# Copying the roots of a pair of heads to all rows through DRAM instead of by identity products

## What was changed

The 8 columns of roots (128 x 8, f32) go to DRAM in transposed order (E4 on SP), and a new item, E4b, two steps later, copies them from there to 64 rows for each head, into the half of `ea` that held the squares. E5 comes 18 steps after the end of the pair, not 14; it takes no PSUM bank, reads both factors from SBUF, and writes into the ring of four buffers of keys and values (`kst`), from which the branch is stored. The list of due items is kept sorted, and items are forced out by a rule that looks at each of them.

```diff
--- before.py
+++ after.py
@@ -325,25 +325,29 @@
     end_prologue = len(order)
     prev, chain = None, []
 
+    def flush(due):
+        for c in [c for c in chain if due(c)]:
+            order.append(c[1])
+            chain.remove(c)
+
     def values():
         order.append(("V", prev))
         for c in chain:
             c[0] -= 1
-        while chain and chain[0][0] <= 0:
-            order.append(chain.pop(0)[1])
+        flush(lambda c: c[0] <= 0)
         if prev.last:
 
-            while prev.h % 2 == 0 and chain and 4 * chain[0][1][1] + chain[0][1][2] <= 4 * prev.j + prev.h // 2 - 2:
-                order.append(chain.pop(0)[1])
-            if prev.h % 2:
-
-                while chain and chain[0][1][0] not in ("E4", "E5"):
-                    order.append(chain.pop(0)[1])
+            if prev.h % 2 == 0:
+                flush(lambda c: 4 * c[1][1] + c[1][2] <= 4 * prev.j + prev.h // 2 - 2)
+            else:
+
+                flush(lambda c: c[1][0] not in ("E4", "E4b", "E5"))
             order.append(("E0", prev.j, prev.h))
             if prev.h % 2:
                 a = (prev.j, prev.h // 2)
                 chain.extend([n, (kind,) + a] for n, kind in
-                             ((2, "E1"), (4, "E2"), (6, "E2b"), (10, "E3"), (12, "E4"), (14, "E5")))
+                             ((2, "E1"), (4, "E2"), (6, "E2b"), (10, "E3"), (12, "E4"), (14, "E4b"), (18, "E5")))
+                chain.sort(key=lambda c: c[0])
 
     periods = plan_periods([len(steps[j]) for j in SLOTS])
     for j in SLOTS:
@@ -438,6 +442,7 @@
     hres = nc.dram_tensor("hres", [NSLOT * CH, D], F32).ap()
     sumd = nc.dram_tensor("sumd", [2, 2, 1024], F32).ap()
     recd = nc.dram_tensor("recd", [2, 1024], F32).ap()
+    rootd = nc.dram_tensor("rootd", [2, 8, 128], F32).ap()
 
     def sb(name, shape, dt):
         return es.enter_context(nc.sbuf_tensor("sb_" + name, list(shape), dt))
@@ -512,7 +517,6 @@
     bmr = [sb("bmr%d" % i, [128, 512], F32) for i in range(2)]
     ea2 = [sb("ea%d" % i, [128, 2 * CH], F32) for i in range(2)]
     er = sb("er", [128, 2 * CH], F32)
-    odst2 = [ea[:, CH:CH + CH // 2].bitcast(BF16) for ea in ea2]
     esc = sb("esc", [128, 16], F32)
     erc = sb("erc", [128, 8], F32)
     memTb = merged[:, :, 0:256]
@@ -539,7 +543,7 @@
     TGNO = {item: i for i, item in enumerate(TGKEYS)}
     MGKEYS = list(numbered(("y", "z2")))
     MGNO = {item: i for i, item in enumerate(MGKEYS)}
-    KST = list(numbered(("k", "v")))
+    KST = list(numbered(("k", "v", "E5")))
     KNO = {key: i for i, key in enumerate(KST)}
 
 
@@ -665,7 +669,7 @@
     for i in range(4):
         S["qx", i] = es.enter_context(nc.semaphore("dma_qx%d" % i))
         N["qx", i] = Tally(16)
-    for n in ("gb", "const", "csmall", "mem", "sum0", "sum1", "sumc", "rec", "recb", "xst", "xt", "od", "odt"):
+    for n in ("gb", "const", "csmall", "mem", "sum0", "sum1", "sumc", "rec", "recb", "root", "rootb", "xst", "xt", "odt"):
         S[n] = es.enter_context(nc.semaphore("dma_" + n))
         N[n] = Tally(16)
 
@@ -813,16 +817,6 @@
                 for qb in range(4):
                     ins = e.matmul(ps[:, k * 512 + 2 * qb:k * 512 + 2 * qb + 2], lhsT=ea[:, CH + qb * 128:CH + (qb + 1) * 128],
                                    rhs=blk[:, :], start=True, stop=True)
-                ins.then_inc(pe, 1)
-                nPE.mark(item)
-            elif kind == "E5":
-                e.wait_ge(pool, nPOOL[("E4",) + item[1:]])
-                k = take(item, i)
-                for qb in range(4):
-                    for hl in range(2):
-                        ins = e.matmul(ps[64 * hl:64 * hl + 64, k * 512 + qb * 128:k * 512 + (qb + 1) * 128],
-                                       lhsT=erc[:, 2 * qb + hl:2 * qb + hl + 1].to_broadcast([128, 64]),
-                                       rhs=identf[:, :], start=True, stop=True, tile_position=(0, 64 * hl))
                 ins.then_inc(pe, 1)
                 nPE.mark(item)
             elif kind == "mb":
@@ -1067,9 +1061,9 @@
                 ea = ea2[h // 2 % 2]
                 if h % 2 == 0:
                     if h >= 4:
-                        e.wait_ge(S["od"], N["od"][j, h // 2 - 2])
+                        e.wait_ge(dve, nDVE["read", ("E5", j, h // 2 - 2)])
                     elif j:
-                        e.wait_ge(S["od"], N["od"][j - 1, h // 2 + 2])
+                        e.wait_ge(dve, nDVE["read", ("E5", j - 1, h // 2 + 2)])
                     e.tensor_copy(out=ea[:, :], in_=bank(4, 1024)).then_inc(dve, 1)
                 else:
                     e.wait_ge(S["sum0"], N["sum0"][j, h - 1])
@@ -1104,14 +1098,21 @@
                 nDVE.mark(("gated", j, hp))
             elif kind == "E4":
                 _, j, hp = item
+                old = (j, hp - 1) if hp else (j - 1, 3)
+                if old[0] >= 0:
+                    e.wait_ge(S["root"], N["root"][old])
                 e.wait_ge(pe, nPE[item])
                 e.tensor_scalar(out=erc[:, :], in0=psum(item, 8), scalar1=64.0 * RMS_EPS, scalar2=None, op0=ALU.add).then_inc(dve, 1)
                 nDVE.mark(("read", item))
             elif kind == "E5":
                 _, j, hp = item
+                n = KNO[item]
+                if n >= NKST:
+                    e.wait_ge(S["kst", n % NKST], N["kst", n % NKST][KST[n - NKST]])
                 e.wait_ge(dve, nDVE["gated", j, hp])
-                e.wait_ge(pe, nPE[item])
-                e.tensor_tensor(out=odst2[hp % 2], in0=psum(item), in1=ea2[hp % 2][:, 0:CH], op=ALU.mult).then_inc(dve, 1)
+                e.wait_ge(S["rootb"], N["rootb"][j, hp, 1])
+                e.tensor_tensor(out=kst[n % NKST][:, :], in0=ea2[hp % 2][:, CH:2 * CH], in1=ea2[hp % 2][:, 0:CH], op=ALU.mult
+                                ).then_inc(dve, 1)
                 nDVE.mark(("read", item))
             elif kind == "ln1":
                 key = item[1:]
@@ -1484,7 +1485,9 @@
             elif what == "od":
                 if i:
                     e.wait_ge(pe, nPE["y", i - 1, 7, 1])
-                e.wait_ge(S["od"], N["od"][i, 3])
+                for hp in range(4):
+                    n = KNO["E5", i, hp]
+                    e.wait_ge(S["kst", n % NKST], N["kst", n % NKST]["E5", i, hp])
                 e.dma_start(out=o_diff[:, :, :], in_=odd[i, :, :, :].rearrange("h p c -> p h c")).then_inc(S["odt"], 16)
                 N["odt"].mark(i)
             elif what == "bm":
@@ -1572,8 +1575,23 @@
             elif kind == "E5":
                 _, j, hp = item
                 e.wait_ge(dve, nDVE["read", item])
-                e.dma_start(out=odd[j, hp, :, :], in_=odst2[hp % 2]).then_inc(S["od"], 16)
-                N["od"].mark((j, hp))
+                n = KNO[item]
+                e.dma_start(out=odd[j, hp, :, :], in_=kst[n % NKST][:, :]).then_inc(S["kst", n % NKST], 16)
+                N["kst", n % NKST].mark(item)
+            elif kind == "E4":
+                _, j, hp = item
+                e.wait_ge(pool, nPOOL[item])
+                e.dma_start(out=rootd[hp % 2, :, :].rearrange("a p -> p a"), in_=erc[:, :], allow_slow_non_contiguous=True).then_inc(S["root"], 16)
+                N["root"].mark((j, hp))
+            elif kind == "E4b":
+                _, j, hp = item
+                e.wait_ge(S["root"], N["root"][j, hp])
+                e.wait_ge(pe, nPE["E4", j, hp])
+                for hl in range(2):
+                    e.dma_start(out=ea2[hp % 2][64 * hl:64 * hl + 64, CH:2 * CH],
+                                in_=rootd[hp % 2, :, :].rearrange("(a g) p -> g a p", g=2)[hl:hl + 1, :, :]
+                                .to_broadcast([64, 4, 128])).then_inc(S["rootb"], 16)
+                    N["rootb"].mark((j, hp, hl))
             elif kind == "E1":
                 _, j, hp = item
                 e.wait_ge(S["sum1"], N["sum1"][j, 2 * hp + 1])
```

## The program it belongs to

```python
def rms_norm(x, g):
    xf = x.astype(jnp.float32)
    y = xf * lax.rsqrt(jnp.mean(jnp.square(xf), axis=-1, keepdims=True) + RMS_EPS)
    return (y * g.astype(jnp.float32)).astype(x.dtype)

# in hybrid_layer; x is (4, 8192, 1024), 8 heads of 64 values
att = differential_attention(q, k, v, lam)
att = rms_norm(att, diff_norm_g) * (1.0 - lam_init)
o_diff = att.reshape(b, s, BRANCH_WIDTH) * jax.nn.silu(diff_z)
```

## Baseline

| what | value |
|---|---|
| time, median of 3 runs | 3171.49 us (3165.22 to 3341.2) |
| the profiled execution, its own time | 3164.71 us |
| span of its slowest core | 3163.1 us |
| spans of the 8 cores | 3132.9 to 3163.1 us |
| PE busy | 2521.8 us (80%) |
| ACT busy | 1825.5 us (58%) |
| DVE busy | 1449.7 us (46%) |
| POOL busy | 440.9 us (14%) |
| chain that ended last, by engine | PE 59%, DVE 11%, DMA 10%, issue 9%, ACT 6% |
| packets under 512 B, of all | 259728 of 465627 |

### Its profile

The page is one execution under the profiler, slowest core; times in us unless marked ns, Lnnn a source line. Parts: engine busy times, 40 slices in busy tenths (PEclk is TensorE's granted clock), DMA queues, the critical chain, the costliest instruction groups (busy, mean ns, idle before and its releaser), DMA issues.

```text
span 3163.1 us, 52166 instructions; the slowest of 8 cores (3132.9 to 3163.1 us)
## 1 busy us (share of the span) xinstructions
PE 2521.8 (80%) x14152; PEld 1044.1 (33%) x14152; DVE 1449.7 (46%) x2264; ACT 1825.5 (58%) x1966; POOL 440.9 (14%) x464
## 2 busy tenths in 40 slices
PE   2346647878887899789987799888998998899867
PEld 1112223333333333233333333333333333333333
DVE  3254344455447443654426534445435344433435
ACT  1023325656655676557764677666775767777631
POOL 1010010011101111111102201102111111111112
PEclk9668778989998999989998999999999999999979
DMA  9945567557545453443545345443545344434423
GB/s 182 191 128 137 104 130 158 145 122 182 150 124 154 123 153 103 147 140 98 155 115 151 99 113 145 144 108 99 152 112 166 98 109 126 130 97 116 117 78 118
DMA packets 465627, 412.67 MB, mean 130 GB/s; under 512 B 259728, under 2 KB 343312, under 8 KB 463312
## 3 DMA queue, kind: packets, MB, share of 16 engines
q1 hardware_dynamic: 453040, 386.40, 44.3%
q0 software_dynamic: 12320, 22.94, 5.7%
HBM read 364.49 MB, written 85.46 MB: 142 GB/s over the span
## 4 chain that ended last, share of the span: by engine, by line
PE 59%; DVE 11%; DMA 10%; issue 9%; ACT 6%; SPq 2%; POOL 2%; DVEq 0%; ACTq 0%; POOLq 0%
PE ps L726 31%; PE ps L801 16%; PE ps L776 7%; ACT sb_pt L960 6%; DMA hres<-sb_row 2%; DMA wbf_cb<-w_cb 1%; PE ps L823 1%; DMA sb_esc<-sumd 1%; DMA ktd_own<-sb_kst 1%; DVE sb_stt L1005 1%; DVE sb_row L1128 1%; DVE sb_er L1078 1%; PE ps L833 1%; DVE sb_stt L1007 1%; PE ps L814 1%
## 5 line engine op out<-in xcount | busy, mean ns | idle before, releaser
L960 ACT ACTIVATE sb_pt<-ps,sb_bmr 128x1024 bf16<-128x1024 f32 (+3 forms) x1596 | 1611.1, 1060 | 1040.6 <-PE ps L776 843.3
L801 PE MATMUL ps<-sb_pt,sb_vbuf 128*128 128x512 bf16 (+3 forms) x3192 | 818.4, 380 | 126.2 <-DVE sb_er L1078 45.9
L726 PE MATMUL ps<-sb_xTt,sb_wr 128*128 128x512 bf16 (+1 forms) x2624 | 691.2, 392 | 47.4 <-DVE sb_rm L1222 11.4
L801 PEld LDWEIGHTS ps<-sb_pt,sb_vbuf 128*128 128x128 bf16 x3192 | 301.7, 100 | 493.7 <-issue 207.1
L1189 DVE COPY sb_tg<-ps 128x512 f32<-128x512 f32 x288 | 198.6, 690 | 508.1 <-PE ps L726 507.8
L776 PE MATMUL ps<-sb_QX,sb_kbuf 32*128 32x512 bf16 (+3 forms) x1610 | 310.6, 380 | 112.5 <-ACT sb_pt L960 64.5
L726 PEld LDWEIGHTS ps<-sb_xTt,sb_wr 128*128 128x128 bf16 x2624 | 236.4, 100 | 370.7 <-issue 156.6
L776 PE MATMUL ps<-sb_QT,sb_kbuf 32*128 32x512 bf16 (+3 forms) x1582 | 304.8, 380 | 60.6 <-ACT sb_pt L960 56.8
L726 PE MATMUL ps<-sb_xT,sb_wr 128*128 128x512 bf16 x992 | 278.8, 411 | 26.2 <-DVE sb_xT L1152 12.3
L1285 DVE SCALAR_TENSOR_TENSOR sb_mg<-sb_tg,ps 128x512 f32<-128x512 f32 x192 | 131.7, 686 | 139.4 <-PE ps L726 133.0
L996 ACT ACTIVATE sb_tg<-sb_tg,sb_bg 128x512 f32<-128x512 f32 x192 | 138.0, 720 | 83.8 <-DVE sb_tg L1189 83.6
(11 more groups left out here) (114 smaller groups left out, 2205.9 us busy)
## 6 DMA issues: line engine op xcount, KB each, us to landing
sb_wr<-wbf_cb SPq DMA_DIRECT2D x456, 256.0 KB, 3.6
sb_wbr<-wbf_br SPq DMA_DIRECT2D x64, 384.0 KB, 3.6
sb_row<-x_own SPq DMA_DIRECT2D x32, 512.0 KB, 5.0
sb_row<-x_oth SPq DMA_DIRECT2D x32, 512.0 KB, 4.9
sb_wv<-wbf_v SPq DMA_DIRECT2D x16, 1024.0 KB, 7.9
hres<-sb_row SPq DMA_DIRECT2D x32, 512.0 KB, 4.0
sb_er<-recd SPq DMA_DIRECT2D x64, 256.0 KB, 4.7
sb_row<-hres SPq DMA_DIRECT2D x32, 512.0 KB, 4.3
```

The costliest lines, as they stand in the source:

```text
L726: ins = e.matmul(out, lhsT=l, rhs=r, start=(n == 0), stop=(n == len(pairs) - 1))
L801: ins = e.matmul(ps[:, (4 + c) * 512 + lo:(5 + c) * 512], lhsT=vb[:, tile_of(s, half), c0:c0 + 128], rhs=pt[:, half, c * 512 + lo:(c + 1) ...
L960: e.activation(out=pt[:, half, :].rearrange("p (c q) -> p c q", c=2)[:, :, lo:CH], in_=ps[:, 2 * half * 512:(2 * half + 2) * 512].rearrang ...
```

## On the chip

Change in run time: +11.3%.

The changed kernel takes 3552.11 us (median of 6 runs, 3523.09 to 3694.36). It stands to the kernel before as 1.1135 to 1, 95% interval 1.1114 to 1.1156: about 360 us slower. Some executions, of most kernels here, had a die at a lower clock; medians and ranges hold them, the ratios don't. The profiled execution took 3523.09 us, and its slowest core 3521.6 us.

What follows compares the result with a forecast made beforehand. TensorE, 80% busy and holding most of the chain of waits, was taken as the bound where the change acts. A gain of 45 us less 31 of costs gave about 15 us faster: 3152 us, range 3110 to 3195.

Steps and rivals of the forecast that it cites:

- the 4 byte writes of the roots: Transposed write of the roots to DRAM: no profile row matched it, so its landing was estimated at 4 to 6 us.
- The nearest rows that the prediction named: Profile rows used to price the added transfers: loads of 128 byte pieces 2.3 us, a copy to 64 rows 4.7 us.
- the two steps (8 us) before the copies: Mid-run, two steps before the copy (8 us) and four after it (16 us) were to cover both transfers.
- A rival: Late 4 byte writes make in-order SyncE hold back key loads, 4 us a pair, 130 us: near 3250 us; slower-by-over-2% chance 0.07.
- Taking the products that copied the roots off TensorE: Removing 32 root copies from TensorE, about 58 us of work and 35 us of the chain: worth 35 to 58 us.
- the costs of 31 us: Sum of costs set against the 45 us gain: 24 us in the first slot and 7 us at the end.
- two added transfers a pair: Transfers added per pair of heads, counted as two, with a third more queue time for SyncE.
- The first slot: Run's first slot: forced-out items leave transfers uncovered for three pairs, some 8 us each, 24 us.
- The end: End of the run, where the chain runs through power and copy: two transfers replacing 2 us of products add 7 us.
- The buffers of keys: Branch leaving through the key buffers: should cost nothing, their stores being long done.

## Review

### Why the prediction was wrong

The forecast was 3152 us, 15 less than before; the kernel took 3552.11 us, 11.35% more by the ratio.

Main cause. The transposed write of the roots puts 128 pieces of 4 bytes side by side in each run of 512 bytes of DRAM. It takes 11.45 to 25.70 us on the chain of waits, and while it lasts the core's other transfers hardly move (4 GB/s behind one write, 128 ahead of it): loads of keys take up to 24.72 us where their median was 3.0, and TensorE runs out of keys (165.0 us of its waits, 14.7 before). Added alone to the old kernel, with nobody waiting for it, this write cost 8.0% (254 us). With the same bytes written in rows of 32 bytes, which land in 1.9 us, the whole change took 3148.99 us, 0.9% less than the kernel before (its roots come back in the wrong order, which changes values and not the work). With every 4 byte piece in 512 bytes of its own, the write, alone in the old kernel, cost 0.4%.

The account. The change lost 11.35%. The write by itself explains 8.0 points, and the rest of the change gives back 0.9; by subtraction 4.2 points, some 130 us, are left. The likely place is what waits for the write here, SyncE's 236.6 us before the copies back and VectorE's 186.1 us before the last product (48.1 with the write in rows), but parts of these overlap, and no run shows it. Part of the price runs through TensorE's clock: over the span the granted clock of the cores, a mean of stretches at 1.2 GHz (0.5) and at 2.4 GHz (1), was 0.853 to 0.883 after and 0.921 to 0.929 before, with TensorE busy 72% and 80% of the span, and the same 13640 PE instructions were busy 2552.1 us after and 2486.9 us with the write in rows.

The step that failed: "the 4 byte writes of the roots have no row, I take 4 to 6 us, an estimate", and with it that such a write costs only whoever waits for it. The 17 us on the chain are about three times that. The nearest rows that the prediction named had pieces of 128 bytes; they say nothing of 128 pieces that meet in 512 bytes. What was built on it went with it: the two steps (8 us) before the copies did not cover the write, so SyncE waited in 27 of 32 pairs. The larger part of the loss, the 254 us, is a term that the sum put at nothing: what the write does to other transfers while it is under way.

A rival pointed the right way, at the wrong size and by the wrong path. It gave 3250 us if late writes made SyncE, which works in order, hold back loads of keys by 4 us a pair. The loads were late, but the loss was 10.1 us a pair, and the larger part came without any wait of SyncE: the transfer itself held the loads. Nothing in the forecast had one small transfer stop others that are in flight with it. With the write moved to GpSimd's queue the changed kernel still took 1.1117 times the old one's time.

Taking the products that copied the roots off TensorE was priced about right. With the write in rows the kernel gained 28 us net; the forecast was 45 less 31, 15 us (14 by the sum; off the median of 3171.49 us that makes 3157, not 3152, and nothing hangs on it). PE was busy 34.9 us less (2521.8 to 2486.9). In part two errors met here: the costs of 31 us were too high, as the next two points show, and a gain of 28 us with hardly any cost is less than the 35 to 58 forecast for the removal. Also, two added transfers a pair were counted where there are three, a write and two copies back.

The first slot, whose short heads force the items out together, wasn't the cost of 24 us that it was priced at. With the write in rows VectorE did wait there, for three pairs as forecast, 10.05, 7.44 and 21.18 us on core 1; yet on that core the fourth pair's power began 10.7 us earlier than before and the ninth's 16.6, so no delay by these waits shows. Over the whole run the last product waited 48.1 us for its roots, no more than the 49.8 us that it had waited for TensorE's products before.

The end was over-priced as well: 7 us were forecast, 1.4 measured: from the last power of the roots on GpSimd to the last instruction core 1 took 107.2 us with the write in rows and 105.8 before. The write and the copies took 2.50 and 3.19 us at the end of the slowest core's chain.

The buffers of keys cost nothing that shows, as forecast: with the write in rows, where the branch also leaves through them, VectorE waited 66.5 us in all for stores of keys to free them, and 66.7 before.

### What to carry to other kernels

A transfer of 4 KB isn't small by its bytes: look at what its pieces do in DRAM. Write in the order in which the data lie (here 1.9 us for 17), or keep the pieces apart (3.7 us). Both prices are of the write alone: the order must then be turned round on the way back or elsewhere, and no run here did that. If no row of a profile has the access pattern that a change adds, its price is the widest term of the forecast; and a slow transfer must be charged to all transfers of the core that run with it, not only to whoever waits for it.

### What the runs showed of the hardware

- 128 pieces of 4 bytes in one 512 byte run cost the kernel 4.4% over 32 writes, 512 pieces in four such runs 6.9%, 1024 in eight 8.0%, and 1024 pieces, each in its own run, 0.4%.
- While such a write is under way the core moves next to nothing: 4 GB/s for 16 us, 128 ahead of it; in another pair it moved 8 GB/s with the pieces side by side and 215 with each in 512 bytes of its own.
- The hold-up crosses queues: behind a write on GpSimd's queue the core, whose transfers nearly all go through SyncE's, moved 3 GB/s for 16 us, 126 ahead of it. The Trainium skill, "Trainium Kernel Development and Optimization", section Key Constraints, says that transfers of the SP, ACT and POOL queues all run on the same 16 engines, and that issuing from several saves only time of issue; this case's runs agree that another queue saves nothing, 1.1117 times the old kernel's time against 1.1135.
- The Trainium skill, "DMA: Bandwidth & Descriptors", section Specifications, says that below 512 bytes the engine does a read-modify-write. No run here shows that step itself. Size alone doesn't tell the cost here: pieces of 4 bytes landed in 3.7 us apart, and side by side in 11.45 us at the least on the changed kernel's chain.
